# PEER expert sums: every second slot fetched with its token halves exchanged, two slots summed on four quarters of TensorE

**Profiler page.** How to read it: one execution, slowest core, us unless ns; L and a number is a source line. 1 busy time by engine, 2 the same in 40 slices (tenths; PEclk the granted TensorE clock), 3 DMA queues, 4 the chain that set the end, 5 groups by cost and what they waited for, 6 DMA issues and landing times. The chain is left out here.

```text
span 2091.9 us, 20132 instructions
## 1 busy us (share of the span) xinstructions
PE 1651.6 (79%) x6315; PEld 1013.4 (48%) x6315; DVE 1248.6 (60%) x2894; ACT 619.4 (30%) x1695; POOL 641.2 (31%) x526
## 2 busy tenths in 40 slices
PE   7978856898588987769589879867777657877777
PEld 6668734677245554657245557523333223333333
DVE  4246744126699646898575367986666445555554
ACT  2122232112265424242458423322323211111111
POOL 0000000002133324343234234433444254555451
PEclk9959985599699998989799999988999979999998
DMA  4200000135799978586689899889999799999997
GB/s 161 85 1 1 1 31 0 68 128 223 304 371 391 389 291 332 216 323 227 224 302 342 306 361 406 342 343 419 422 421 417 320 413 420 420 421 421 420 420 295
DMA packets 88212, 596.31 MB, mean 285 GB/s; under 512 B 11268, under 2 KB 14468, under 8 KB 16952
## 3 DMA queue, kind: packets, MB, share of 16 engines
q0 software_dynamic: 73728, 536.90, 63.8%
q1 hardware_dynamic: 13240, 57.46, 7.5%
q10 hardware_dynamic: 1152, 0.81, 0.1%
HBM read 593.04 MB, written 2.10 MB: 284 GB/s over the span
## 5 line engine op out<-in xcount | busy, mean ns | idle before, releaser
L202 POOL DMA_INDIRECT ring<-in_expert_uv,idx x352 | 441.4, 1254 | 1208.7 <-DVE gates L1443 501.8
L293 PE MATMUL acc<-ring,diag 128*128 128x512 f32 x1208 | 584.3, 631 | 116.3 <-ACT diag L276 109.6
L245 DVE CUSTOM_DVE_ANT_0 ring<-ring,y 128x1024 f32<-128x1024 f32 x352 | 419.6, 1222 | 108.6 <-DMA ring<-in_expert_uv,idx 106.8
L293 PEld LDWEIGHTS acc<-ring,diag 128*128 128x128 f32 x1208 | 233.9, 202 | 409.8 <-issue 407.0
L1699 PE MATMUL acc<-big_ring,big_diag 128*128 128x512 f32 x640 | 315.4, 651 | 99.2 <-ACT big_diag L1686 99.0
L1663 DVE CUSTOM_DVE_ANT_0 big_ring<-big_ring,y 128x1024 f32<-128x1024 f32 x160 | 195.9, 1226 | 187.2 <-DMA big_ring<-in_expert_uv,stage 187.2
L1699 PEld LDWEIGHTS acc<-big_ring,big_diag 128*128 128x128 f32 x640 | 129.6, 208 | 284.9 <-issue 153.6
L1644 POOL DMA_INDIRECT big_ring<-in_expert_uv,stage x160 | 195.0, 1219 | 178.7 <-PE acc L1699 148.6
L267 ACT ACTIVATE acts<-dots 128x2 f32<-128x2 f32 x176 | 35.6, 202 | 394.2 <-DVE dots L245 290.9
L1497 PE MATMUL key_banks<-xnT,w_blocks 128*128 128x256 f32 x512 | 117.6, 384 | 1.6 <-DVE xnT L1542 1.6
L1682 ACT ACTIVATE big_acts<-big_dots 128x4 f32<-128x4 f32 x40 | 8.2, 206 | 338.8 <-DVE big_dots L1663 338.8
(11 more groups left out here) (310 smaller groups left out, 1933.7 us busy)
## 6 DMA issues: line engine op xcount, KB each, us to landing
w_blocks<-in_w_in SPq DMA_DIRECT2D x18, 1024.0 KB, 8.4
w_blocks<-in_w_pq SPq DMA_DIRECT2D x16, 1024.0 KB, 4.9
w_blocks<-in_w_out SPq DMA_DIRECT2D x8, 1024.0 KB, 7.5
ring<-in_expert_uv,idx POOLq DMA_INDIRECT x352, 9.4
big_ring<-in_expert_uv,stage POOLq DMA_INDIRECT x160, 27.4
h<-in_x SPq DMA_DIRECT2D x4, 512.0 KB, 6.2
keysT<-in_keysT SPq DMA_DIRECT2D x2, 1024.0 KB, 4.7
out<-h SPq DMA_DIRECT2D x4, 512.0 KB, 3.1
```

The costliest lines, as they stand in the source:

```text
L202: pool.indirect_dma_start(self.ring[:, k, :], None, self.uv, row).then_inc(self.full[k], 16)
L245: dve.tensor_tensor_reduce(out=self.ring[:, k, 0:D], in0=self.ring[:, k, 0:D], in1=self.xn[:, tt, :], scale=1.0, scalar=0.0, op0=ALU.mult, ...
L293: mm = pe.matmul(self.acc[:, a * 512:(a + 1) * 512], self.diag[:, m % DRING, :], self.ring[:, k, D + a * 512:D + (a + 1) * 512], start=ins ...
```

**Old kernel.**

- time, median of 3: 2090.82 us
- the profiled execution: 2093.73 us, span 2091.9 us
- mean granted clock of TensorE: 0.885
- PE busy: 1651.6 us (79%)
- DVE busy: 1248.6 us (60%)
- ACT busy: 619.4 us (30%)
- moved by DMA: 596.31 MB, mean 285 GB/s
- sum on TensorE in the 352 slots (L293): 584.3 us busy
- sum on VectorE (L222): 64.2 us busy, 50 times

**Task.**

```python
def peer(xn, w_pq, sub_keys, expert_u, expert_v):
    ...                                   # top 16 per head: experts, gates = softmax(scores)
    def block(args):
        xb, eb, gb = args                 # tokens, their experts, their gates
        h = jnp.einsum('ped,pd->pe', expert_u[eb], xb)
        return jnp.einsum('pe,ped->pd', jax.nn.gelu(h, approximate=False) * gb, expert_v[eb])
```

**Change tried.** The first 256 slots (two tiles of tokens) go in pairs. The second slot of a pair is gathered by an index list whose halves of 64 tokens are exchanged, so that tokens 0 to 63 lie on partitions 64 to 127 and the reverse; gates and the tokens' vectors are copied in exchanged form by SyncE. The diagonal is then cut into 64x64 blocks: for each pair TensorE issues two groups of four matmuls of 64 by 64 by 512, each group with one block on each quarter of the array, the two slots on different halves of the columns (and so different PSUM banks), and the second group waits for the first. VectorE sums no slots. The ring has 8 buffers instead of 9, stays in place for `mix_rest` as 8 of its 16 buffers, and the last stage before `mix_rest` issues its first 8 fetches.

```diff
-DRING, RING, SMALL, PAIR = 4, 9, 12, 2
+DRING, RING, SMALL, PAIR = 4, 8, 12, 2
+CROSSED, HALF = 2 * SLOTS, P // 2
...
-        self.by_dve = []
-        for k, n in SHARE.items():
-            end = {"delta_rule": n, "out_project": n, "score_and_choose": n * 3 // 5}.get(k, 0)
-            self.by_dve += [m < end and m // PAIR % 2 == 1 for m in range(n)]
+        self.by_dve = [False] * total
...
+    def is_crossed(self, i):
+
+        return i % PAIR == 1 and i < CROSSED
+
+    def cross_choice(self, sp, tt, g):
+
+        n = SLOTS // 2
+        at = slice(tt * SLOTS + g * n, tt * SLOTS + (g + 1) * n)
+        for dst, src in ((self.idx_x, self.idx), (self.gates_x, self.gates)):
+            for a, b in ((0, HALF), (HALF, 0)):
+                sp.dma_start(dst[a:a + HALF, at], src[b:b + HALF, at]).then_inc(self.crossed, 16)
+
+    def cross_xn(self, sp, tt):
+
+        if tt:
+            sp.wait_ge(self.dotted, tt * SLOTS)
+        for a, b in ((0, HALF), (HALF, 0)):
+            sp.dma_start(self.xn_x[a:a + HALF, :], self.xn[b:b + HALF, tt, :]).then_inc(self.xn_crossed, 16)
...
-    def pool(self, pool, n):
+    def pool(self, pool, n, last=False):
...
-        for i in self._next("pool", min(self.granted + AHEAD, self.total) - self.at["pool"]):
+        end = self.total + RING if last else min(self.granted + AHEAD, self.total)
+        for i in self._next("pool", end - self.at["pool"]):
             k = i % RING
-            row = bass.IndirectOffsetOnAxis(ap=self.idx[:, i:i + 1].bitcast(U32), axis=0)
+            row = bass.IndirectOffsetOnAxis(ap=(self.idx_x if self.is_crossed(i) else self.idx)[:, i:i + 1]
+                                            .bitcast(U32), axis=0)
+            if self.is_crossed(i):
+                pool.wait_ge(self.crossed, 64 * (i // (SLOTS // 2) + 1))
...
-            for a in range(2):
-                mm = pe.matmul(self.acc[:, a * 512:(a + 1) * 512], self.diag[:, m % DRING, :],
-                               self.ring[:, k, D + a * 512:D + (a + 1) * 512],
-                               start=inside and opens, stop=False, skip_group_check=True)
-            mm.then_inc(self.combined, 1)
+            if i >= CROSSED:
+                for a in range(2):
+                    mm = pe.matmul(self.acc[:, a * 512:(a + 1) * 512], self.diag[:, m % DRING, :],
+                                   self.ring[:, k, D + a * 512:D + (a + 1) * 512],
+                                   start=inside and opens, stop=False, skip_group_check=True)
+                mm.then_inc(self.combined, 1)
+            elif i % PAIR == 1:
+
+                for a in range(2):
+                    if a:
+                        pe.wait_ge(self.first_half, i // PAIR + 1)
+                    elif i > 1:
+                        pe.wait_ge(self.combined, i - 1)
+                    for j, c in ((i - 1, a), (i, 1 - a)):
+                        for r in range(2):
+                            rows_in = slice(r * HALF, (r + 1) * HALF)
+                            o = r if j < i else 1 - r
+                            mm = pe.matmul(self.acc[o * HALF:(o + 1) * HALF, c * 512:(c + 1) * 512],
+                                           self.diag[rows_in, j % DRING, rows_in],
+                                           self.ring[rows_in, j % RING, D + c * 512:D + (c + 1) * 512],
+                                           start=(i - 1) % SLOTS == 0 and a == 0, stop=False, skip_group_check=True)
+                    if a == 0:
+                        mm.then_inc(self.first_half, 1)
+                mm.then_inc(self.combined, PAIR)
...
-            mix.pool(pool, upto(0, 10))
+            mix.pool(pool, upto(0, 10), tt == XT - 1)
...
+        more = t.sb("more_ring", [P, BIG - RING, 2 * D])
+        ring = [mix.ring[:, (done + k) % RING, :] if k < RING else more[:, k - RING, :] for k in range(BIG)]
```

More of the change, by code:

```diff
@@ L153, in __init__ @@
         self.acc, self.out, self.uv = acc, out, dram["expert_uv"]
-        self.ring = t.sb("ring", [P, RING, 2 * D])
+        self.ring = whole.sb("ring", [P, RING, 2 * D])
         self.dots, self.acts = t.sb("dots", [P, SMALL]), t.sb("acts", [P, SMALL])
@@ L165, in __init__ @@
         self.summed, self.due, self.sums = whole.sem("summed"), [0, 0], 0
-        self.by_dve = []
-        for k, n in SHARE.items():
-            end = {"delta_rule": n, "out_project": n, "score_and_choose": n * 3 // 5}.get(k, 0)
-            self.by_dve += [m < end and m // PAIR % 2 == 1 for m in range(n)]
+        self.by_dve = [False] * total
+        self.idx_x, self.gates_x = t.sb("idx_crossed", [P, CROSSED], I32), t.sb("gates_crossed", [P, CROSSED])
+        self.xn_x = t.sb("xn_crossed", [P, D])
+        self.first_half = whole.sem("first_half")
+        self.crossed, self.xn_crossed = whole.sem("crossed"), whole.sem("xn_crossed")
         self.dve_upto = [sum(self.by_dve[:i]) for i in range(total + 1)]
         self.pe_upto = [i - n for i, n in enumerate(self.dve_upto)]
+    def is_crossed(self, i):
[11 more added lines that the diff above has]
+            sp.dma_start(self.xn_x[a:a + HALF, :], self.xn[b:b + HALF, tt, :]).then_inc(self.xn_crossed, 16)
     def _next(self, engine, n):
@@ L244, in dve @@
                 dve.wait_ge(self.gelued, (i - SMALL) // PAIR + 1)
-            dve.tensor_tensor_reduce(out=self.ring[:, k, 0:D], in0=self.ring[:, k, 0:D], in1=self.xn[:, tt, :],
+            x = self.xn[:, tt, :]
+            if self.is_crossed(i):
+                x = self.xn_x[:, :]
+                dve.wait_ge(self.xn_crossed, 32 * (tt + 1))
+            dve.tensor_tensor_reduce(out=self.ring[:, k, 0:D], in0=self.ring[:, k, 0:D], in1=x,
                                      scale=1.0, scalar=0.0, op0=ALU.mult, op1=ALU.add,
@@ L268, in act @@
             act.wait_ge(self.gelued, i // PAIR + 1)
+            if i < CROSSED:
+                act.wait_ge(self.crossed, 64 * (i // (SLOTS // 2) + 1))
             for m in range(PAIR):
+                gate = (self.gates_x if self.is_crossed(i + m) else self.gates)[:, i + m:i + m + 1]
                 act.activation(self.weights[:, b + m:b + m + 1], self.acts[:, b + m:b + m + 1], ACT.Copy,
-                               scale=self.gates[:, i + m:i + m + 1]).then_inc(self.scaled, 1)
+                               scale=gate).then_inc(self.scaled, 1)
             if self.by_dve[i]:
@@ L357, in _ @@
             W.load(sp, ends)
+            if choice:
+                for g in range(2):
+                    sp.wait_ge(choice.ready, g + 1)
+                    mix.cross_choice(sp, 1, g)
         @block.gpsimd
@@ L579, in _ @@
             sp.dma_start(grow[:], rows(dram["gdn_norm"], P)).then_inc(s["vec_in"], 16)
+            if part:
+                mix.cross_xn(sp, 1)
         @block.gpsimd
@@ L1471, in _ @@
             sp.dma_start(keysT[:], dram["keysT"]).then_inc(s["k_full"], 16)
+            if own:
+                mix.cross_xn(sp, 0)
             W.load(sp, [(s["q_mm"], 2 * (a + 1)) for a in range(H)])
+            if own:
+                for g in range(2):
+                    sp.wait_ge(choice.ready, g + 1)
+                    mix.cross_choice(sp, xt[0], g)
         @block.gpsimd
@@ L1610, in mix_rest @@
         ident, done = cst["ident"], mix.at["pe"]
-        assert done % BIG == 0 and set(mix.at.values()) == {done}
+        assert done % BIG == 0 and mix.at == {"pool": done + RING, "dve": done, "act": done, "pe": done}
         stage = t.sb("stage", [P, 2, BIG], I32)
-        ring = t.sb("big_ring", [P, BIG, 2 * D])
+        more = t.sb("more_ring", [P, BIG - RING, 2 * D])
+        ring = [mix.ring[:, (done + k) % RING, :] if k < RING else more[:, k - RING, :] for k in range(BIG)]
         dots, acts, weights = (t.sb("big_" + n, [P, BIG]) for n in ("dots", "acts", "weights"))
         diag = t.sb("big_diag", [P, BIG, P])
-        full = [t.sem(f"big_row_full{i}") for i in range(BIG)]
+        full = [mix.full[(done + k) % RING] if k < RING else t.sem(f"big_row_full{k}") for k in range(BIG)]
+        rounds = [(done + k) // RING + 1 if k < RING else 1 for k in range(BIG)]
         staged, issued, dotted, gelued = t.sem("staged"), t.sem("issued"), t.sem("big_dotted"), t.sem("big_gelued")
@@ L1634, in _, with group @@
         def _(pool):
-            def group(count, at, hf):
+            def group(count, at, hf, held=0):
                 pool.tensor_copy(stage[:, hf, :], idx[:, at]).then_inc(staged, 1)
                 pool.wait_ge(staged, count + 1)
-                for k in range(BIG):
+                for k in range(held, BIG):
                     row = bass.IndirectOffsetOnAxis(ap=stage[:, hf, k:k + 1].bitcast(U32), axis=0)
@@ L1643, in group @@
                     pool.sem_inc(issued, 1)
-                    pool.indirect_dma_start(ring[:, k, :], None, dram["expert_uv"], row).then_inc(full[k], 16)
-            pairs = (last - first) // 2
+                    pool.indirect_dma_start(ring[k], None, dram["expert_uv"], row).then_inc(full[k], 16)
```

(16 more changed lines are left out.)

**After the run.** New time over old: 1.0129, so slower.

The changed kernel takes 2118.53 us (median of four runs, 2110.01 to 2126.77) against 2091.28 us (2090.58 to 2092.33) for the kernel before: a ratio of 1.0129, 95% interval 1.0095 to 1.0164. It is 27 us slower, and its own four runs spread over 17 us where the four of the kernel before spread over 2 us (over 8 us in the longer series of 7 to 13 runs beside the experiments).

The account below looks back on a forecast made before the run. The prediction took DMA to bound the gain, at most some 130 us from 560 to 1400 us, and counted a third, 40 us. With 12 us for the prefetch, about 52 us in all, it forecast 2038 us, range 1985 to 2145 us.

Parts of the forecast that it names:

- The quarters stream at once: TensorE's sums of pairs: two full-length passes instead of four, about 2.35 us a pair, about 300 us for 128 pairs.
- The way to a slower time: TensorE's sums: second records hold back the next quarter, 4.9 us a pair, time about 2130 us; chance of slower 0.41.
- a third of DMA's spare time: From 560 to 1400 us: of at most some 130 us that DMA allows, a third counted as gain, 40 us.
- VectorE's sums as time that VectorE loses: 50 sums on VectorE removed: VectorE loses 64.2 us, which becomes TensorE work.
- the smaller ring: Fetch buffers: the ring shrinks by one, given among the reasons to count only a third of the gain, 40 us.
- The share of 0.84 from 560 to 1400 us: DMA busy 0.63 to 0.95 there, about 0.84 on average, so a gain of at most some 130 us.
- two waits of 0.2 us inside a pair: Pair sums on TensorE: perhaps 0.2 us for each wait between halves, included in about 2.35 us a pair.
- The prefetch across the change of rings: Eight rows prefetched refill the slice that fell to 320 GB/s, 52 us long: 12 us gained.
- DMA as the bound of the last stages: The last stage's 160 slots stay DMA-bound at up to 421 GB/s, 2.49 us a slot; TensorE's speed does not matter.

**Why the prediction was wrong.**

The forecast was 52 us faster, 2038 us; the measured outcome is 27 us slower (2118.5 against 2091.3 us). Its main cause: two slots had to be summed and released as one, and that coupling cost 66 us, nearly all of the 78 us that the four quarters won; the ring that shrank from 9 to 8 buffers and the sums taken from VectorE cost the other 40 us. Three runs show this as a ladder of medians: 2091.3 us before; 2130.9 us with a ring of 8 and no sums on VectorE; 2196.7 us with, in addition, pairs that are started, waited for and released together, along with the change's copies of exchanged lists and its prefetch, by full-array matmuls; 2118.5 us with the quarters. 39.6 + 65.8 - 78.2 = 27.2. The steps belong to this order: with the quarters' shorter sums the coupling by itself may cost less than 66 us, and no kernel can have the quarters without it. The 78 us are net of the clock, which fell from 0.896 to 0.858 with the quarters; its share was not separated.

- **The quarters stream at once: right.** The forecast was 2.35 us for a pair; the trace shows 2.27 us at full clock (3.60 to 3.67 us for two slots before) and 330 us for all 128, forecast as 300, as some of the pairs ran at the lower clock (4.04 us each). Against the 398 us of the 206 slots that they replace, TensorE loses 68 us and not 100. The Trainium skill, TensorE: Matmul & The Clock Gate, section "Part 3: Packing small matmuls", says that small matmuls on different tiles of the array run at the same time; with that the trace agrees (two groups of four matmuls in 2.27 us, against 3.60 us for the same sum by four full-array matmuls).
- **The way to a slower time: right in its side, wrong in its reason.** It was that each float32 matmul's second record would hold back the next quarter, with 4.9 us for a pair. The pair took 2.27 us, and TensorE's sums fell by 69 us instead of growing by some 225 us. The loss came from elsewhere; that this way's 2130 us lies near the measured time is luck.
- **The step that failed: the gain counted as 40 us, a third of DMA's spare time, with no price for what was given up for it.** The prediction named VectorE's sums as time that VectorE loses, and the smaller ring only as a reason to round down. By stages, the spare time lay in delta_rule (DMA busy for 0.71 of 245 us) and latent_attention (0.78 of 160 us), and these took 4 and 10 us longer instead of less. (The share of 0.84 from 560 to 1400 us comes out as 0.83, so 145 us of spare time and not 130 us; this changes little.) VectorE's sums and the ninth buffer are both means to free a buffer early, and the fetches waited for buffers: 469 us in all between 502 and 1420 us. The ring of 8 alone, in the kernel before, made it 2111.5 us (20 us more); VectorE's sums moved to TensorE by full-array matmuls, 2115.5 us (24 us more). Between two changed kernels the ninth buffer was again worth 15 us (2103.9 us), while VectorE's sums, put back beside the quarters, won nothing (2125.7 us). So in place of 40 us won by a third of the spare time there were 78 us won by the quarters and 106 us given up for them.
- **Coupling: priced only as two waits of 0.2 us inside a pair.** Those were about right in size (0.33 us for both in the full-array version); what they and the rest do to the time was put at nothing. A pair starts when its second row is there and frees two buffers at its end; within it, TensorE waits for its first half. Taking those waits away in the full-array version won 26 to 29 us (2196.7 to 2167.8 us). The coupled sum also lost its place: in attention, one slot per head used to fill TensorE's gap while ScalarE copies the probabilities. Coupled, the gap was empty for 0.82 us a head, with the pair behind it. With the pair moved into the gap alone, the changed kernel took 2103.0 us, 13 to 16 us less. How the rest of the full-array version's 66 us divides between late release and place was not separated. Up to delta_rule the coupled kernels with those waits lose 12 to 22 us (its first matmul at 783 to 793 us against 771 us), and with the waits gone 9 us remain. The cause there is not one: with full-array pairs the 16 us come at full clock in the projection and with no wait for its weights; in the changed kernel TensorE's sums are shorter, but the clock fell (0.99 to 0.89 in the first part) and TensorE waits 9.1 us for the last block of weights, which landed 22.9 us after its issue instead of 12.9 us. The copies of the exchanged lists were not tried apart.
- **The clock: no term in the forecast.** It fell from 0.885 to 0.858 in the mean, and to 0.50 under single pairs, which then took 4.04 us instead of 2.27 us. That filling TensorE with useless matmuls brought it back (0.904) at 2177.8 us shows no more than that this is no cure; how much of the 27 us the clock is stays open.
- **The prefetch across the change of rings: over-sized.** Forecast 12 us; the last stage is 6 us shorter (424 to 418 us), and the slice that had fallen to 320 GB/s still falls, to 360 GB/s. It was not taken out alone.
- **DMA as the bound of the last stages: right.** From 1668 us before and 1700 us after, both run near 400 GB/s on average, 421 GB/s in most slices, so of what was lost in front no more than these 6 us was won back.

**What to carry to other kernels.**

Where transfers wait for buffers, price a faster consumer by how early each buffer comes free, not by the busy time that it saves: a buffer less, a release in twos and a second consumer taken away each cost 15 to 66 us here against a gain of 78 us. Before two work items are fused into one, list the gaps that each of them filled singly, and move the fused one into the gap that hides most; that alone gave back 13 to 16 of the 27 us.

**What the hardware showed that was not expected.**

- Four float32 matmuls of 64 by 64 by 512 on the four quarters, with eight weight-load records, follow each other in groups of about 1.2 us (the weight loads of one pair's two groups begin at 643.11 and 644.30 us), while one full-array slot, two matmuls, takes 1.8 us. So the two records of a float32 matmul did not hold back the next quarter here: by such a hold-up the pair would have taken 4.9 us.
- Less work on TensorE went with a lower clock, and more work with a higher one: the mean granted clock was 0.885 before, 0.858 with the quarters, 0.849 with the quarters and VectorE's sums put back, 0.901 with VectorE's sums moved to TensorE as full-array matmuls, and 0.904 with useless matmuls added. From 1376 to 1458 us of the kernel after it was 0.71. Three pairs there followed 5.2 to 7.9 us in which TensorE stood idle; each ran at a granted clock of 0.50, which is the level of 1.2 GHz, and took 4.04 us instead of 2.27 us:

```profile
1390.44 4.04 PE L343 MATMUL acc<-ring,diag 64*64 64x512 f32 x16 [5.24 <-ACT diag L310]
1399.95 4.04 PE L343 MATMUL acc<-ring,diag 64*64 64x512 f32 x16 [5.47 <-ACT diag L310]
1411.91 4.05 PE L343 MATMUL acc<-ring,diag 64*64 64x512 f32 x16 [7.91 <-PEq L1511]
```

- TensorE's work other than the sums went from 751.9 to 781.8 us busy (the page's total less the sums, before and after) though it is the same work. Not all of it is the clock: at full clock, sixteen matmul records of the projection behind a pair on the quarters took 3.72 us instead of 3.62 us.
- Of the kernel after's four runs, the fastest has the highest clock and the slowest the lowest: 2110.0 us at 0.863, 2117.1 and 2120.0 us at 0.857 and 0.858, 2126.8 us at 0.855. Which causes which is not shown.
- Two waits of TensorE on its own earlier matmuls cost 0.33 us per pair in the full-array version (3.60 to 3.92 us and 3.67 to 4.00 us).
